# One modulation product moved ahead of gate matmuls in a mixer, and a gated-query multiply moved from VectorE to GpSimd

## What was changed

Modulation chunk 17 (GATE_ADA[2]) is loaded and multiplied before the gate tiles of chunk win(10), which in turn comes one place later in the ring. The product of GATE_ADA[3] comes ahead of `spectrum_half(0)` instead of behind it. In block two the multiply that makes GQD (`gate_queries`) is issued by GpSimd, behind the memset of GSC[d] for each direction, and counts on `gsc_clear`; the waits of the other engines are counted anew for that.

```diff
@@ -225,9 +225,9 @@
 
         def win(j):
 
-            return WIN + j + sum(len(b) for b in BEHIND[:j]) if j < 8 else WIN + (23, 24, 27, 30)[j - 8]
-
-        GATE_ADA = [WIN + 25, WIN + 26, WIN + 28, WIN + 29, WIN + 31]
+            return WIN + j + sum(len(b) for b in BEHIND[:j]) if j < 8 else WIN + (23, 24, 28, 30)[j - 8]
+
+        GATE_ADA = [WIN + 25, WIN + 26, WIN + 27, WIN + 29, WIN + 31]
 
         def cols(w, a, n):
             return w[:, bass.ds(a, n)].rearrange("(k p) n -> p k n", p=P)
@@ -285,7 +285,7 @@
             for j in range(12):
                 n = win(j)
                 load(n, cols(T["w_in"], WIN_ORDER[j] * 512, 512), as_cols(n))
-                for i in BEHIND[j] if j < 8 else ([], [15, 16], [17, 18], [19])[j - 8]:
+                for i in BEHIND[j] if j < 8 else ([], [15, 16, 17], [18], [19])[j - 8]:
                     n += 1
                     src = cols(T["ada_w"], (4 + i) * 512, 512) if i < 8 else cols(T["ada_w_2"][0], (i - 8) * 512, 512)
                     load(n, src, as_cols(n))
@@ -777,6 +777,7 @@
                         mm(ps[4 + part], HFW[:, tb, ft * P:(ft + 1) * P], UN[:, tb, :], tb == 0, tb == 1, "u_spec" if part and tb else None)
 
             ada(GATE_ADA[1], 6, 6, 1, 5)
+            ada(GATE_ADA[2], 6, 6, 2, 5)
             for nt in range(2):
                 gate_tile(10, nt)
             pe.wait_ge(S("o_inverse"), 1)
@@ -788,10 +789,9 @@
             for nt in range(2, 4):
                 gate_tile(10, nt)
             chunk_used()
-            ada(GATE_ADA[2], 6, 6, 2, 5)
+            ada(GATE_ADA[3], 6, 6, 3, 5)
             pe.wait_ge(S("un_ready"), 2)
             spectrum_half(0)
-            ada(GATE_ADA[3], 6, 6, 3, 5)
             for nt in range(2):
                 gate_tile(11, nt)
             spectrum_half(1)
@@ -1125,7 +1125,7 @@
 
                 def g_scores(d, part):
                     g = 2 * l + d
-                    pe.wait_ge(S("gq_ready"), 2 * g + 1)
+                    pe.wait_ge(S("gq_ready"), g + 1)
                     if part and nx == 4:
                         pe.wait_ge(S("g_masked"), (0, 8, 16, 20)[g] + 4)
                     for ch in half_of(part):
@@ -1169,7 +1169,7 @@
                 pe.wait_ge(S("y_ready"), 10 * l + 4)
                 g_intra(0, 0)
                 g_intra(0, 1)
-                pe.wait_ge(S("gq_ready"), 4 * l + 2)
+                pe.wait_ge(S("gsc_clear"), 4 * l + 2)
                 g_inter(0)
                 g_keys(1)
                 g_scores(1, 0)
@@ -1177,7 +1177,7 @@
                 g_scores(1, 1)
                 g_intra(1, 0)
                 g_intra(1, 1)
-                pe.wait_ge(S("gq_ready"), 4 * l + 4)
+                pe.wait_ge(S("gsc_clear"), 4 * l + 4)
                 g_inter(1)
                 w_out = as_cols(first + 16)
                 woh, wol = WOh.rearrange("p (k n) -> p k n", k=KT), as_cols(first + 17, slot=low)
@@ -1835,10 +1835,16 @@
                 head_args(2)
                 pool.wait_ge(S("r_head"), RT_H * l + 1)
                 head_args(3)
+                def gate_queries(d):
+                    pool.wait_ge(S("g_exp"), 3 * (2 * l + d) + 3)
+                    G.tensor_tensor(GQD[d][:, :, 0:W], GQD[d][:, :, 0:W], GQ[:, :, 0:W], ALU.mult).then_inc(S("gsc_clear"), 1)
+
                 pool.wait_ge(S("r_head"), RT_H * l + 4)
                 G.memset(GSC[0], 0.0).then_inc(S("gsc_clear"), 1)
+                gate_queries(0)
                 pool.wait_ge(S("y_ready"), 10 * l + 4)
                 G.memset(GSC[1], 0.0).then_inc(S("gsc_clear"), 1)
+                gate_queries(1)
                 phase_end(pool, f"l{l}_att")
 
                 def low_w1(i, u):
@@ -2395,12 +2401,8 @@
                     V.tensor_tensor(GKM[d], GKM[d], GK, ALU.mult)
                     V.tensor_tensor(GQM[d][:, :, 0:W], GQM[d][:, :, 0:W], GQ[:, :, 0:W], ALU.mult).then_inc(S("gq_ready"), 1)
 
-                def gate_queries(d):
-                    dve.wait_ge(S("g_exp"), 3 * (2 * l + d) + 3)
-                    V.tensor_tensor(GQD[d][:, :, 0:W], GQD[d][:, :, 0:W], GQ[:, :, 0:W], ALU.mult).then_inc(S("gq_ready"), 1)
-
                 def gate_masks(d, part):
-                    dve.wait_ge(S("gsc_clear"), 2 * l + d + 1)
+                    dve.wait_ge(S("gsc_clear"), 4 * l + 2 * d + 1)
                     for ch in range(2 * part, min(nx, 2 * part + 2)):
                         dve.wait_ge(S("g_scores"), (0, 4, 8, 10)[2 * l + d] + (ch | 1) + 1)
                         for par in range(2):
@@ -2444,11 +2446,9 @@
                 gate_masks(0, 1)
                 dve.wait_ge(S("r_head"), 4 * l + 4)
                 gate_args(1)
-                gate_queries(0)
                 gate_states(0)
                 end_product(1)
                 gate_products(1)
-                gate_queries(1)
                 gate_masks(1, 0)
                 gate_masks(1, 1)
                 gate_states(1)
```

## What the kernel has to compute

```python
def adaln(cvec, w, b):
    m = jax.nn.silu(cvec) @ w + b
    return [t[..., None, :] for t in jnp.split(m, 6, axis=-1)]

def merge_branches(y_a, y_b, g_logits, w_pa, w_pb, w_o):      # block one
    g_a, g_b = jnp.split(g_logits, 2, axis=-1)
    mixed = jax.nn.sigmoid(g_a) * (y_a @ w_pa) + jax.nn.sigmoid(g_b) * (y_b @ w_pb)
    return mixed @ w_o

def step(s, blk):                                             # GLA in block two, chunk by chunk
    qc, kc, vc, gc = blk
    cum = jnp.cumsum(gc, axis=-2)
    cum_last = cum[..., -1:, :]
    q_dec = qc * jnp.exp(cum)
    k_inv = kc * jnp.exp(-cum)
    k_end = kc * jnp.exp(cum_last - cum)
    scores = jnp.where(mask, jnp.einsum('bhtd,bhsd->bhts', q_dec, k_inv), 0.0)
    o = jnp.einsum('bhts,bhsv->bhtv', scores, vc) + jnp.einsum('bhtd,bhdv->bhtv', q_dec, s)
    s_new = jnp.exp(cum_last[..., 0, :])[..., :, None] * s + jnp.einsum('bhsd,bhsv->bhdv', k_end, vc)
    return s_new, o
```

## The kernel as it stood

| what | value |
|---|---|
| time, median of 3 runs | 2024.89 us (2023.66 to 2031.88) |
| the profiled execution's own time | 2023.66 us |
| its span | 2021.9 us |
| busy share over the span | TensorE 96%, weight loads 69%, VectorE 36%, ScalarE 30%, GpSimd 19% |
| after the scan, 299 to 354 us | TensorE busy 54.48 of 55 us, granted clock 1.00, DMA share 0.80 |
| expert loop, 450 to 890 us | TensorE busy 439.99 of 440 us, granted clock 1.00, DMA share 1.00 |
| attention of layer 0, 1118 to 1166 us | TensorE busy 41.14, VectorE 37.45, ScalarE 24.41, GpSimd 9.46 of 48 us, granted clock 0.89 |
| attention of layer 1, 1761 to 1792 us | TensorE busy 24.37, VectorE 25.09, ScalarE 15.65, GpSimd 3.61 of 31 us, granted clock 0.83 |

### Profiler output for the unedited kernel

One profiled execution on the slowest core, in us unless ns is written; L12 is line 12 of the kernel. 1 busy time (PEld: TensorE's weight loads), 2 busy tenths in 40 slices (PEclk: granted clock), 3 DMA queues, 4 the chain that ended last, 5 costly groups with the idle time before them and its releaser, 6 DMA issues.

```text
span 2021.9 us, 27449 instructions
## 1 busy us (share of the span) xinstructions
PE 1938.1 (96%) x11522; PEld 1399.6 (69%) x11522; DVE 727.8 (36%) x1213; ACT 610.7 (30%) x931; POOL 390.7 (19%) x205
## 2 busy tenths in 40 slices
PE   5999999999999999998999899999999999888998
PEld 2777787864444444446887757777777778678998
DVE  1625153332222222225243844222222535564333
ACT  2523112032222222223112534222233511545454
POOL 2000000110000000005001331433333310424664
PEclk8999999989999999998999899999999999989999
DMA  9469717449999999982323104444444223414451
GB/s 359 164 245 356 291 64 297 183 186 397 428 427 423 422 424 425 425 353 73 125 84 111 48 31 144 148 146 161 172 146 146 85 87 122 169 43 158 176 182 48
DMA packets 120214, 428.38 MB, mean 212 GB/s; under 512 B 5691, under 2 KB 23142, under 8 KB 107457
## 3 DMA queue, kind: packets, MB, share of 16 engines
q1 hardware_dynamic: 118016, 416.56, 53.5%
q0 software_dynamic: 2112, 10.57, 1.4%
HBM read 426.07 MB, written 1.05 MB: 211 GB/s over the span
## 4 chain that ended last, share of the span: by engine, by line
PE 64%; PEld 18%; issue 7%; DVE 3%; ACT 3%; POOL 2%; DMA 2%; PEldq 0%; DVEq 0%; POOLq 0%; SPq 0%; ACTq 0%
PE bank L527 62%; PEld bank L527 18%; DMA ring<-in_ada_w 2%; PE bank L542 2%; DVE H L1908 1%; DVE H_low L1915 0%; PEldq L506 0%; POOL arena L1823 0%; POOL arena L1822 0%; POOL arena L1827 0%; POOL arena_r L1863 0%; POOL arena L1825 0%; DVE arena L2407 0%; POOL arena L1828 0%; POOL ring_low L1849 0%
## 5 line engine op out<-in xcount | busy, mean ns | idle before, releaser
L527 PE MATMUL bank<-arena_r 128*128 128x512 f32 (+1 forms) x2112 | 600.1, 351 | 11.6 <-ACT arena_r L1340 5.4
L527 PE MATMUL bank<-arena_r,ring_low 128*128 128x512 f32 (+2 forms) x1792 | 561.6, 347 | 5.4 <-DVE H_low L1915 5.3
L527 PEld LDWEIGHTS bank<-arena_r 128*128 128x128 f32 x2112 | 375.0, 190 | 103.9 <-issue 46.6
L527 PEld LDWEIGHTS bank<-arena_r,ring_low 128*128 128x128 f32 (+1 forms) x1792 | 329.2, 189 | 51.4 <-issue 6.1
L527 PE MATMUL bank<-arena 128*128 128x64 bf16 (+8 forms) x2588 | 305.1, 282 | 30.4 <-DMA arena<-in_hy_filt_w 11.5
L527 PEld LDWEIGHTS bank<-arena 128*128 128x128 bf16 (+4 forms) x2588 | 188.1, 131 | 133.3 <-issue 96.4
L527 PE MATMUL bank<-ring,arena 128*64 128x512 f32 x1024 | 278.2, 595 | 1.1 <-ACT arena L1509 0.7
L527 PE MATMUL bank<-H_low,arena_r 128*128 128x512 f32 (+1 forms) x672 | 216.4, 339 | 0.0
L2465 DVE SCALAR_TENSOR_TENSOR X<-bank,mod,X 128x256 f32<-128x256 f32 x216 | 94.6, 479 | 316.2 <-PE bank L527 316.2
L1849 POOL TENSOR_TENSOR ring_low<-ring,arena_r 128x2048 fp32r<-128x2048 f32 x32 | 146.9, 4616 | 140.6 <-ACT arena_r L1699 70.9
L1354 ACT ACTIVATE arena<-bank 128x512 f32<-128x512 f32 (+2 forms) x106 | 51.4, 496 | 395.8 <-PE bank L527 395.8
(11 more groups left out here) (287 smaller groups left out, 1967.2 us busy)
## 6 DMA issues: line engine op xcount, KB each, us to landing
ring<-in_moe_w_gate SPq DMA_DIRECT2D x32, 2048.0 KB, 13.6
ring<-in_w_mlp SPq DMA_DIRECT2D x32, 2048.0 KB, 8.7
ring<-in_w_in SPq DMA_DIRECT2D x26, 2048.0 KB, 8.2
ring<-in_ada_w SPq DMA_DIRECT2D x24, 2048.0 KB, 12.0
ring<-in_moe_w_up SPq DMA_DIRECT2D x17, 2048.0 KB, 9.1
H<-in_moe_w_down SPq DMA_DIRECT2D x16, 2048.0 KB, 15.9
arena<-in_moe_w_up SPq DMA_DIRECT2D x15, 2048.0 KB, 9.4
ring<-in_moe_w_down SPq DMA_DIRECT2D x15, 2048.0 KB, 16.3
```

Of the source, the lines that this page charges most:

```text
L527: ins = nc.tensor.matmul(o, l, r, start=start, stop=stop, skip_group_check=True)
```

## A guess before measuring

TensorE was taken to set the pace both between scan and merge and in attention. A 2.1 us stall less a 1.7 us gain gave +0.4 us on 2024.9, so 2025.0 us, range 2020.5 to 2030.5.

## Measured

The edit cost 0.66% of the run time.

| what | before | changed kernel |
|---|---|---|
| time, median of 9 runs | 2023.4 us | 2036.6 us |
| range of the 9 runs | 2022.27 to 2031.88 | 2035.01 to 2044.7 |
| ratio, with its 95% interval | 1 | 1.0066 (1.0051 to 1.0083) |
| profiled execution: span | 2021.9 us | 2033.8 us |

The changed kernel is slower by 0.66%, some 13 us, where no change was forecast.

What follows compares the result with a forecast made beforehand.

Steps and rivals of the forecast that it cites:

- The attention step: Attention: multiply moved to GpSimd lets states, keys, scores and masks of direction 1 come 1.13 and 0.60 us earlier; gain about 1.7.
- idle, so free: Attention, layer 0: GpSimd is idle, needs about 2.5 us from 1134.2, ten microseconds before the multiply's reader.
- removing the second multiply from VectorE gives nothing: Attention, each layer: the second multiply runs while VectorE waits for scores, so its removal gains nothing.
- The stall: Gate tile 10, behind the scan: chunk lands at 309.1, TensorE arrives about 307.0 and stalls about 2.1 us, never regained.
- its way to end slower: Scan to merge: the stall drops TensorE's clock to 0.83 over 55 us, adding 11 us, 2036 us; slower by over 0.5%: 0.04.
- That reordering gains nothing: Between scan and merge: TensorE busy 54.5 of 55 us, so products placed ahead of waits fill at most 0.5 us.

## Review

### Why the prediction was wrong

It forecast 2025.0 us, from 2020.5 to 2030.5, as the sum of a stall of 2.1 us and a gain of 1.7; the changed kernel took 2036.6 beside 2023.4, a ratio of 1.0066 (1.0051 to 1.0083).

**The main cause.** Two costs, both of them waits of TensorE on a path where it is the bottleneck. First, the multiply that moved to GpSimd collides with VectorE's own two-tensor operations: with only this multiply moved the kernel took 7.9 us more (4.3 to 11.3), and with the multiply of direction 1 then held back until VectorE's product was done it was 6.5 us faster again, at a ratio of 1.0004 to before. Second, TensorE reaches gate tile 10 before its weights have landed, as the load and the product of a modulation chunk now stand ahead of them: with only the modulation part of the change the kernel took 6.3 us more (2.6 to 9.9). A single wait added to the kernel before at that place, which lets TensorE idle for 4.2 us, cost 8.7 us (5.5 to 11.9).

**The attention step was wrong, sign included.** The prediction said that the states and all behind them would come 1.13 us earlier in layer 0 and 0.60 in layer 1, and that GpSimd would do the multiply in about 2.5 us while it was idle, for nothing. Two pieces held: the state copy did move up by the length of the multiply, and GpSimd took 2.37 us undisturbed. What failed is "idle, so free". The prediction looked at whether GpSimd and the reader had time, not at what VectorE was doing in those 2.4 us. In the changed kernel VectorE's product of queries took 3.36 us instead of 1.22 in layer 0 and 1.75 instead of 0.68 in layer 1, because GpSimd's multiply had started 0.1 us before it, and TensorE idled 3.32 us for it in layer 0. One operation earlier in the layer took 1.96 us instead of 0.69. So a gain of 1.1 us was paid with 1.3 + 2.1 us in layer 0. From the first scores to the first sum of squares, layer 0's attention took 30.5 us with the multiply on GpSimd (in both kernels that had it unheld), 26.4 to 28.0 in the five that left it on VectorE, and 26.7 with the second one held back. At nearly the same granted clock (0.83 and 0.82) the difference is 2.5 to 2.7 us.

The trace of the kernel before already held such a collision, with an operation that has nothing to do with the multiply. GpSimd's `head_args` operation (L1827) started 0.09 us behind a two-tensor operation of VectorE and took 1.92 us; with VectorE idle it took 0.92:

```profile
1113.58 1.23 DVE L2374 SCALAR_TENSOR_TENSOR H<-H 128x1024 f32<-128x1024 f32 x1 [1.08 <-ACT H L1640]
1113.67 1.92 POOL L1827 TENSOR_SCALAR arena<-arena 128x256 f32<-128x256 f32 x1
...
1122.21 0.92 POOL L1827 TENSOR_SCALAR arena<-arena 128x256 f32<-128x256 f32 x1
```

The forecast also said that removing the second multiply from VectorE gives nothing, as it ran while VectorE waited. That is so (in the kernel before VectorE idles 1.12 us for TensorE behind it), but the move made it harmful: on GpSimd the multiply starts as soon as ScalarE's exponential is there, and in both layers that was within 0.1 us of the moment at which VectorE started the product.

The Trainium skill, SBUF — State Buffer, sections "Who interferes with whom" and "Summary: rules for kernel authors", states the rule: a VectorE instruction with two SBUF inputs contends with a GpSimd instruction that reads SBUF, and the second of them to issue is fully blocked until the first has finished. The trace agrees: VectorE's product ended 1.08 us after GpSimd's multiply did (its own length is 1.22); when VectorE was first, GpSimd took 3.33 us for 2.37; an operation with one input in PSUM ran in its usual 0.69 us beside the multiply.

**The stall was foreseen and its size nearly right; its price was not.** Forecast: the chunk lands 10.4 us after its issue and TensorE idles about 2.1 us. It landed after 10.6 us, and TensorE idled 2.54, and 3.06 (landing after 11.1 us) with only the modulation part of the change. What was left out is what follows the idle: the 32 matmuls behind it took 8.86 us instead of 7.17, at a mean granted clock of 0.81. The prediction gave the clock as its way to end slower, with 11 us, and held it unlikely "in a busy stretch"; the true size is 1.7 us for this idle, and 2.8 us after one of 4.2 us, put into the kernel before by a single added wait. That the 2036 us it gave for this case is close to the 2036.6 measured is luck: no stretch of 55 us ran at 0.83, and half of the loss came from the attention. From the end of the scan to the merge the modulation part alone cost 4.5 us and not 2.1. When a 1 MB load that ran beside the late chunk was put behind it, the idle at the gate tile and the slow matmuls both went away (7.17 us), and 2.7 of the 4.5 us with them (the time fell by 2.0 us, which is within the noise); the rest was a new wait of 1.92 us for that load. With only the other modulation product moved and the loads left in order, that stretch was 0.3 us shorter than before.

The Trainium skill, TensorE: Matmul & The Clock Gate, section "HAM oscillation — how this bites in real kernels", describes this pattern: a wait for a DMA in which the array idles, and work at the lower clock behind it. The trace agrees for the waits at the gate tile: two idles of 2.5 and 3.1 us gave 1.7 us each, one of 4.2 gave 2.8. In the attention the link is not shown: behind the 3.32 us of idle 24 matmuls took 2.83 us that take 1.53 at full clock, but in the kernel before the same 24 took 2.28 us behind an idle of 0.30.

**That reordering gains nothing was right.** TensorE had 0.5 us of idle there, and the products moved ahead of waits filled none.

**What stays open.** Directly in the traces the two costs are 4.0 us behind the scan, 2.6 us in layer 0's attention and 0.1 in layer 1's: 6.7 of the 11.9 us between the two spans. A further 5.5 us lie ahead of the change, where the changed kernel's trace shows a granted clock of 0.53 for 11 us; in eight traces of kernels that do the same work up to there, that point came between 299.1 and 304.6 us, in no order that follows what was changed. So these 5.5 us cannot be put down to the change. But the medians differ by 13 us too, and in each altered kernel the measured difference was above what its changed stretches show, by 1.6 to 6.6 us (the intervals are 3 to 4 us to each side). The medians of the two parts add up to the whole (6.3 and 7.9 beside 13); the single traces, counted from the end of the scan to the end of the kernel, do not (6.8 and 5.3 us beside 6.5). The times thus put the whole 13 us on the two parts, while the waits seen in the traces account for about half of it. Whether a shift in time moves later stretches at half clock onto busier work, or before happened to lie well, was not tried.

### What to carry to other kernels

Before work is given to an idle engine, lay its time beside the neighbours' timelines and ask what both touch: two f32 tensors in SBUF on VectorE and on GpSimd at the same time cost the second one here about what was left of the first. Both operations followed ScalarE's exponentials, and they met in both directions of both layers. Holding the second multiply of each layer back by one wait, so that it starts when VectorE waits for TensorE, turned a loss of 7.9 us into one of 0.8 that is not told from zero. And when loads go through a ring in order of use, moving one consumer forward moves another chunk back: read the landing time of the chunk that is needed first, and charge the idle at more than its length, here 4.2 us idle for 7.1 us lost (4.2 and 2.8).

### What the runs showed of the hardware that was not expected

- VectorE and GpSimd, each on two SBUF tensors, took turns, whole instructions at a time: 3.36 us for 1.22 when GpSimd was first by 0.09 us, 3.33 for 2.37 when VectorE was first by 0.11 us. GpSimd's memset of 2048 columns (1.8 us) beside VectorE slowed nothing: in the kernel before a product of two SBUF tensors (L2395) ran beside it for 1.0 us and took its usual 1.22 us, and the masks' copies took 1.43 us with and without it.
- An idle of TensorE as short as 2.5 us in a stretch otherwise full brought a mean granted clock of 0.81 over the next 8.8 us; 4.2 us brought 0.71 over 9.8 us.
- A 1 MB load on GpSimd's queue beside a 2 MB chunk on SyncE's queue came with 11.1 us to the chunk's landing, against 7.9 without it (one trace each).
- The same code up to the end of the scan took from 299.1 to 304.6 us in eight traces (one of each kernel); in the slowest the granted clock was 0.53 over 11 us of it.
